# Reordering the last two rounds of a convolutional feed-forward stage, and its hand-over to the next stage

**Profile.** One profiled execution on the slowest core, in us unless ns is written; L12 is line 12 of the kernel. 1 busy time (PEld: TensorE's weight loads), 2 busy tenths in 40 slices (PEclk: granted clock), 3 DMA queues, 4 the chain that ended last, 5 costly groups with the idle time before them and its releaser, 6 DMA issues.

```text
span 1500.0 us, 31317 instructions
## 1 busy us (share of the span) xinstructions
PE 1437.2 (96%) x12748; PEld 1305.6 (87%) x12748; DVE 950.1 (63%) x1272; ACT 679.4 (45%) x858; POOL 165.2 (11%) x185
## 2 busy tenths in 40 slices
PE   6999989999899999998899999999999999999997
PEld 3877679999799998997888999989999899899996
DVE  2655566666755557585568655575565768865556
ACT  4444554545443445753335434453434466533432
POOL 1341023231000003004300000000000012000000
PEclk8999989999999999999999999999999999999999
DMA  9965356666466664430015666657666344476662
GB/s 366 342 229 225 113 158 187 193 179 194 132 185 188 184 190 124 156 126 31 32 59 151 192 188 185 190 158 210 185 187 191 127 149 160 141 217 188 185 187 91
DMA packets 297973, 257.75 MB, mean 172 GB/s; under 512 B 7072, under 2 KB 274336, under 8 KB 294816
## 3 DMA queue, kind: packets, MB, share of 16 engines
q1 hardware_dynamic: 297888, 256.49, 55.2%
HBM read 255.42 MB, written 1.05 MB: 171 GB/s over the span
## 4 chain that ended last, share of the span: by engine, by line
PE 48%; DVE 5%; ACT 2%; issue 1%; DVEq 0%; ACTq 0%
PE ps L140 14%; PE ps L141 14%; PE ps L142 14%; PE ps L1992 3%; ACT arena L448 1%; DVE stats L330 1%; DVE arena L328 1%; PE ps L1983 0%; DVE arena L405 0%; PE ps L378 0%; PE ps L2468 0%; DVE a_parts L2690 0%; DVE gate_m L2293 0%; PE ps L2456 0%; DVE x_tok L353 0%
## 5 line engine op out<-in xcount | busy, mean ns | idle before, releaser
L140 PE MATMUL ps<-actT,a_parts 128*128 128x256 f32 x2176 | 613.8, 282 | 14.3 <-DVE actT L410 6.0
L141 PE MATMUL ps<-actT,a_parts 128*128 128x256 f32 x2176 | 609.5, 280 | 0.0
L142 PE MATMUL ps<-actT,a_parts 128*128 128x256 f32 x2176 | 609.1, 280 | 0.0
L140 PEld LDWEIGHTS ps<-actT,a_parts 128*128 128x128 f32 x2176 | 411.2, 189 | 26.0 <-issue 11.1
L141 PEld LDWEIGHTS ps<-actT,a_parts 128*128 128x128 f32 x2176 | 411.1, 189 | 4.2
L142 PEld LDWEIGHTS ps<-actT,a_parts 128*128 128x128 f32 x2176 | 411.2, 189 | 0.0
L1125 DVE TENSOR_TENSOR a_parts<-a_raw,a_parts 128x2048 fp32r<-128x2048 f32 x100 | 239.6, 2396 | 57.2 <-ACT a_parts L1122 56.9
L1122 ACT ACTIVATE a_parts<-a_raw 128x2048 fp32r<-128x2048 f32 x100 | 190.3, 1903 | 0.0
L1139 DVE TENSOR_TENSOR b_parts<-b_raw,b_parts 128x1024 fp32r<-128x1024 f32 x72 | 88.2, 1225 | 160.5 <-ACT b_parts L1136 160.5
L1136 ACT ACTIVATE b_parts<-b_raw 128x1024 fp32r<-128x1024 f32 x90 | 95.3, 1059 | 171.1 <-PE ps L142 171.1
L142 PE MATMUL ps<-b_parts,hid 128*128 128x512 f32 x400 | 158.3, 396 | 0.0
(11 more groups left out here) (358 smaller groups left out, 1723.4 us busy)
## 6 DMA issues: line engine op xcount, KB each, us to landing
a_raw<-in_ffn_w_gate SPq DMA_DIRECT2D x88, 512.0 KB, 3.9
a_raw<-in_ffn_w_up SPq DMA_DIRECT2D x88, 512.0 KB, 5.1
b_raw<-in_ffn_w_down SPq DMA_DIRECT2D x88, 512.0 KB, 3.2
arena<-in_mod_w SPq DMA_DIRECT2D x24, 1024.0 KB, 8.4
a_raw<-in_f_up_w SPq DMA_DIRECT2D x44, 512.0 KB, 5.0
b_raw<-in_f_down_w SPq DMA_DIRECT2D x22, 512.0 KB, 3.2
a_raw<-in_rwkv_w_in SPq DMA_DIRECT2D x10, 1024.0 KB, 5.2
a_raw<-in_sb_w_in SPq DMA_DIRECT2D x10, 1024.0 KB, 5.0
```

The lines of the kernel that those rows point to most:

```text
L140: pe.matmul(out, lhs[0], rhs[0], start=start, stop=False)
L141: pe.matmul(out, lhs[0], rhs[1], start=False, stop=False)
L142: return pe.matmul(out, lhs[1], rhs[0], start=False, stop=stop)
```

**Old kernel.**

| what | value |
|---|---|
| median time | 1498.46 us |
| the profiled execution's own time | 1501.71 us |
| its span in the trace | 1500.0 us |
| mean granted TensorE clock | 0.983 |
| busy: PE, PEld, DVE, ACT, POOL | 96%, 87%, 63%, 45%, 11% |
| granted clock in each of seven stretches from 355 to 406 us | 1.00 |
| up matmuls in steady work | one of 0.28 us starts every 0.12 us |
| down matmuls in steady work | one of 0.40 us starts every 0.23 us |
| end of the convolutional stage, PE busy in 382 to 388 us | 3.87 us of 6.00 |

**Computes.**

```python
def causal_dwconv(x, w):      # y_t = sum_k w_k x_{t-K+1+k}, one filter of 3 taps for each channel
    ...
def conv_ffn(h, w_up, dw_w, dw_b, w_down):
    u = causal_dwconv(h @ w_up, dw_w) + dw_b      # (256, 2*2816)
    gt, v = jnp.split(u, 2, axis=-1)
    return (jax.nn.silu(gt) * v) @ w_down         # (256, 1024)

# first block, its end
y = conv_ffn(h, f_up_w[i], f_dw_w[i], f_dw_b[i], f_down_w[i])
x = x + gt_f * rmsnorm(y, norm_post_ffn[i])
# second block, its start: x goes, unnormed, into a second feed-forward
x = layer_norm(ALPHA * x + 0.5 * swiglu(x, ffn1_w_gate[i], ffn1_w_up[i], ffn1_w_down[i]), ...)
```

**Change tried.** In the convolutional stage only:

- ScalarE's loop ends one round earlier, and its last two rounds are written out with the steps in another order: up-weight splits come before down-weight splits and before Silu. tile_act is cut into tile_in (newest tap) and tile_silu, tile_dve into tile_conv and tile_gate, so that a split can stand between them.
- VectorE does the low split of the next stage's first weights inside the last round, and takes over a low split of down weights that GpSimd did.
- An up waits for the convolution of the tile two before (conv_done), and no longer for its hidden tile (h_done).
- The last down blocks go in pairs: the accumulator blocks 0 and 1 tile by tile, then blocks 2 and 3; turn_tokens(0) comes behind all of them and not ahead of the last block.
- A Sqrt of one column ahead of the squares has the table of roots loaded there; the sum of the squares goes ahead of the second gated half.
- The tokens' high parts are all made by ScalarE in larger pieces and the low parts by VectorE; keep_busy is 8 there, it was 4.

```diff
+        def whole_act(act):
+            for h, ks in enumerate(QUADS):
+                act.wait_ge(token_turned[1], h + 1)
+                act.activation(actT[:, 0, ks, SECOND], turned_tok[:, 1, ks], ACT.Copy).then_inc(token_hi[1], 1)
+
+        def whole_dve(dve):
+            for h, ks in enumerate(QUADS):
+                dve.wait_ge(token_hi[1], h + 1)
+                dve.tensor_tensor(actT[:, 1, ks, SECOND], turned_tok[:, 1, ks], actT[:, 0, ks, SECOND].bitcast(F32),
+                                  ALU.subtract).then_inc(token_lo[1], 2 - h)
...
+            def tile_silu(act, q, j):
+
+                act.wait_ge(conv_done, j * 2 + (c0 + q + 1))
+                act.activation(cg[:, q], cg[:, q], ACT.Silu).then_inc(gated, 1)
...
             def up_pe(pe, q, j):
                 first = isinstance(j, int) and j == 0
                 pe.wait_ge(ring_a.lo_done, j * 2 + (sa + q + 1))
-                if not first:
+                if not first and conv:
+                    pe.wait_ge(conv_done, j * 2 + (c0 + q - 1))
+                elif not first:
                     pe.wait_ge(h_done, j * 2 + (h0 + q - 1))
...
                     turn_tokens(pe, got, 1)
-                    keep_busy(pe, 4)
+                    keep_busy(pe, 4 if got_norm is not None else 8)
...
-                late = [(block, tile) for block in BLOCKS for tile in tiles if (block, tile) not in early]
+                if conv:
+                    late = [(block, tile) for tile in tiles[2:] for block in BLOCKS[:2]]
+                    late += [(block, tile) for block in BLOCKS[2:] for tile in tiles[2:]]
...
-                    if (t, n) == BLOCKS[3] and tile == tiles[2] and not last:
+                    if (t, n) == BLOCKS[3] and tile == tiles[2] and not last and not conv:
                         turn_tokens(pe, hand, 0)
...
+                if conv:
+                    turn_tokens(pe, hand, 0)
                 if not last:
                     keep_busy(pe, 14)
...
+                if conv:
+                    split_a(act, None, 0, BODY - 2)
+                    tile_act(act, 1, BODY - 3)
+                    split_b(act, None, 0, BODY - 2)
+                    split_a(act, None, 1, BODY - 2)
+                    tile_act(act, 0, BODY - 2)
+                    split_a(act, None, 0, BODY - 1)
+                    split_b(act, None, 1, BODY - 2)
+                    tile_in(act, 1, BODY - 2)
+                    split_a(act, None, 1, BODY - 1)
+                    tile_silu(act, 1, BODY - 2)
+                    tile_in(act, 0, BODY - 1)
                     ring_a.split_hi(act, next_a)
+                    tile_silu(act, 0, BODY - 1)
+                    tile_in(act, 1, BODY - 1)
+                    split_b(act, None, 0, BODY - 1)
+                    split_b(act, None, 1, BODY - 1)
+                    tile_silu(act, 1, BODY - 1)
...
+                    act.activation(stats[:, 0, 15:16], eps[:, 0:1], ACT.Sqrt)
                     square(0)
                     root(0)
                     square(1)
                     root(1)
-                    tokens_act(act, hand, 0, yb, None)
+                    act.wait_ge(token_turned[0], 2 * hand + 2)
+                    act.activation(actT[:, 0, :, FIRST], turned_tok[:, 0], ACT.Copy).then_inc(token_hi[0], 1)
...
-                    split_b(None, pool, 0, BODY - 1)
...
+                if conv:
+                    tile_conv(dve, 1, BODY - 2)
+                    split_a(None, dve, 1, BODY - 1)
+                    tile_gate(dve, 1, BODY - 2)
+                    tile_dve(dve, 0, BODY - 1)
+                    ring_a.split_lo(dve, next_a)
+                    dve.wait_ge(ring_b.lo_done, sb_ + NF - 2)
+                    tile_conv(dve, 1, BODY - 1)
+                    split_b(None, dve, 0, BODY - 1)
+                    tile_gate(dve, 1, BODY - 1)
+                    split_b(None, dve, 1, BODY - 1)
...
                         for n in range(2):
                             dve.wait_ge(sum_ready[t], n + 1)
+                            if n == 1:
+                                dve.tensor_tensor(stats[:, t, 8:9], stats[:, t, 6:7], stats[:, t, 7:8], ALU.add)\
+                                   .then_inc(stat_out[t], 1)
...
                     gated_y(0)
                     updated(0)
-                    ring_a.split_lo(dve, next_a)
                     gated_y(1)
                     updated(1)
+                    dve.wait_ge(token_hi[0], 1)
+                    dve.tensor_tensor(actT[:, 1, :, FIRST], turned_tok[:, 0], actT[:, 0, :, FIRST].bitcast(F32),
+                                      ALU.subtract).then_inc(token_lo[0], 3)
```

More of the change, by code:

```diff
@@ L386, in tokens_act @@
             act.wait_ge(token_turned[t], 2 * i + 2)
[L387 to L393, removed]
+            w, src = slice(t * P, (t + 1) * P), token_view(yb, t)
+            for k in range(4, KD):
+                ins = act.activation(src[:, k], turned_tok[:, t, k], ACT.Identity, bias=col("ln_b", norm * KD + k),
+                                     scale=col("ln_g", norm * KD + k))
+            act_steps.step(act, ins)
             act.activation(actT[:, 0, 4:KD, w], src[:, 4:KD], ACT.Copy).then_inc(token_hi[t], 1)
@@ L401, in tokens_dve @@
                 pair = slice(k, k + 2)
[L402 to L408, removed]
+                for c in range(k, k + 2):
+                    ins = dve.tensor_scalar(token_view(yb, t)[:, c], turned_tok[:, t, c],
+                                            col("ln_g", norm * KD + c), col("ln_b", norm * KD + c), ALU.mult, ALU.add)
+                dve_steps.step(dve, ins)
+                src = token_view(yb, t)[:, pair]
                 dve_steps.step(dve, dve.tensor_copy(actT[:, 0, pair, w], src))
@@ L411, in tokens_dve @@
                                   ALU.subtract).then_inc(token_lo[t], 1)
-            src = (turned_tok[:, t] if norm is None else token_view(yb, t))[:, 4:KD]
-            dve.wait_ge(token_hi[t], i + 1)
+            src = token_view(yb, t)[:, 4:KD]
+            dve.wait_ge(token_hi[t], i + 2)
             dve.tensor_tensor(actT[:, 1, 4:KD, w], src, actT[:, 0, 4:KD, w].bitcast(F32),
@@ L469, in norm_dve_side @@
             first_lo(dve, yb, ACT_COLS).then_inc(token_lo[0], 1)
+        SECOND = slice(P, 2 * P)
+        QUADS = (slice(0, 4), slice(4, KD))
+        def whole_act(act):
[7 more added lines that the diff above has]
+                                  ALU.subtract).then_inc(token_lo[1], 2 - h)
         def take_tokens(i, yb, norm):
             def on_act(act):
-                tokens_act(act, i, 1, yb, norm)
+                if norm is None:
+                    whole_act(act)
+                else:
+                    tokens_act(act, i, 1, yb, norm)
             def on_dve(dve):
                 if norm is None:
-                    tokens_dve(dve, i, 0, yb, norm)
-                tokens_dve(dve, i, 1, yb, norm)
+                    whole_dve(dve)
+                else:
+                    tokens_dve(dve, i, 1, yb, norm)
             return on_act, on_dve, i, norm
@@ L1152, in first_splits, with tile_in @@
                         ring_b.split_lo(dve, gb + 1)
-            def tile_act(act, q, j):
+            def tile_in(act, q, j):
                 first = isinstance(j, int) and j == 0
@@ L1166, in tile_act @@
                     ins.then_inc(conv_in, 1)
[L1167 to L1171, removed]
                 else:
                     act.activation(cg[:, q], gate, ACT.Silu).then_inc(gated, 1)
+            def tile_silu(act, q, j):
+                act.wait_ge(conv_done, j * 2 + (c0 + q + 1))
+                act.activation(cg[:, q], cg[:, q], ACT.Silu).then_inc(gated, 1)
+            def tile_act(act, q, j):
+                tile_in(act, q, j)
+                if conv:
+                    tile_silu(act, q, j)
             def col_at(name, i, j):
@@ L1179, in col_at, with tile_conv, tile_dve, tile_gate @@
                 return par[:, bass.ds(j * 2 + (first_col[name] + i), 1)]
-            def tile_dve(dve, q, j):
+            def tile_conv(dve, q, j):
                 n = f0 + per * q
                 gate, up = ps[:, 4 + q, 0:SEQ], ps[:, 4 + q, SEQ:2 * SEQ]
-                if conv:
[L1186 to L1198, removed]
+                dve.wait_ge(conv_in, j * 2 + (c0 + q + 1))
+                for back in (1, 2):
+                    for buf, src, half in ((cg, gate, 0), (cu, up, NF)):
+                        w = col_at("f_dw_w", (2 - back) * 2 * NF + half + q, j)
+                        if back == 2:
+                            dve.wait_ge(f_step, j * (2 * per) + (n + (1 if half == 0 else 2)))
+                        ins = dve.scalar_tensor_tensor(buf[:, q, back:SEQ], src[:, 0:SEQ - back], w,
+                                                       buf[:, q, back:SEQ], ALU.mult, ALU.add)
+                        if back == 1:
+                            ins.then_inc(f_step, 1)
+                ins.then_inc(conv_done, 1)
```

(58 more changed lines are left out.)

**Effect.** Change in run time: -0.28%.

The changed kernel takes 1497.33 us, the median of 10 runs (1492.21 to 1500.44). The kernel before, run 10 times beside it, has a median of 1501.13 us (1498.33 to 1504.03). The ratio is 0.9972, with a 95% interval from 0.9961 to 0.9983: the change makes the kernel faster by 0.28%, which is 4.2 us of 1501.13 (the two medians themselves are 3.8 us apart). The direction is as forecast.

What follows compares the result with a forecast made beforehand. TensorE was taken to bound the kernel there, at full clock; 5.46 us idle plus about 0.7 us refills, less 1.06 us dummy matmuls, gave about 5.1 us gained, forecasting 1493.3 us, range 1491.6 to 1495.8 us.

Steps and rivals of the forecast that it cites:

- TensorE's waits behind the last tiles: End of the stage: idle of 0.47 us for last down weights, 1.97 us for x_tok, 1.51 us for split tokens would go.
- the up stalls: TensorE's 0.76 and 0.75 us for low splits of the last two up weights would go, as splits start before Silu.
- the down splits: Last rounds: splits of down weights start before Silu and land before TensorE needs them, removing a 0.47 us wait.
- the sum: Hand-over to the next stage: 5.46 us idle plus about 0.7 us refills, against 1.06 us dummy matmuls: about 5.1 us gained.
- its unlikely other side: Next stage's first weights land late, Silu and last convolution wait, TensorE starves, clock drops: near 1502 us; slower 0.03.
- the wait for the tokens: TensorE's 1.51 us behind the second transposes and dummy matmuls would go, larger token casts hiding behind eight dummy matmuls.
- the refills: Refilling TensorE's matmul pipeline after each of five stalls costs 0.1 to 0.2 us, together about 0.7 us saved.
- dummy matmuls: Behind the second transposes: four more on TensorE cost 1.06 us, counted against the gain.
- The idle fields: TensorE's five waits between about 355 and 398 us: 0.76 + 0.75 + 0.47 + 1.97 + 1.51 = 5.46 us, nearly all removed.

Runs made afterwards that it cites:

- run 10: Not a run label: the kernel before, unchanged, was run 10 times beside the changed kernel; median 1501.13 us.

**Why the prediction was right in its direction and wrong in its range.**

**The main cause of the gain: the end of the stage.** The prediction said that TensorE's waits behind the last tiles would go. They did: the new end alone, on the old rounds, shortens the stretch of the trace from the last rounds to the next stage's first Silu from 49.17 to 46.12 us, and with both parts it is 45.22 us. The new rounds on the old end gave no gain that could be measured (1501.56 us against 1500.92 us for the kernel before beside it). The timed gain of the whole change, 0.28%, is 4.2 us. Within the end, the paired down blocks with the transposes behind them are worth 2.08 us in one execution: with them alone undone TensorE again stood 1.03 us for x_tok and had three matmuls less to fill the wait for the last down weights.

**Right: the up stalls go.** The up splits were to land before TensorE needs them. The 0.76 and 0.75 us stalls vanish, and the part up to the first down matmul of round 9 falls from 21.31 to 19.40 us, in all six kernels with the new rounds.

**Wrong: the down splits were to land in time too.** This is the step of the mechanism that failed, and the reason why the stretch is only 3.95 us shorter, where the sum said 5.1 us. TensorE waits 0.95 and 0.60 us for them, where it waited 0.47 us. The prediction named the mechanism only as its unlikely other side, a late load of the next stage's first weights that holds a Silu and, through VectorE's order, the last convolution. It happened in a mild form. ScalarE stood 2.66 us for the load. With this load issued ahead of the last down weights and nothing else altered, the wait was gone and the stretch fell from 45.22 to 43.14 us. So the late load takes 2.08 us off the gain of the stretch in these executions, and up to about 0.7 us less in others (an estimate: with the loads in the same order ScalarE waited 1.93 to 2.66 us in five profiles). It isn't the only way out: with the load as late as ever, and the next stage's low split of 2.29 us moved behind the down splits, the stretch was 43.17 us. The delay needs both in a row. TensorE's clock did not fall here, other than in the forecast's unlikely side: the granted clock from 355 to 398 us is 1.00.

**Why the load was late.** Before the change it landed 2.5 us ahead of ScalarE's copy, after it 2.66 us behind the place where ScalarE was ready for it. More than half of the difference comes from the asking side: counted from the start of the stretch ScalarE wants the weights at 15.03 us, where it wanted them at 17.95 us, as the copy now stands ahead of a Silu and the up stalls are gone. The rest is the load itself, which lands 2.1 us later, 1.4 us of it by a later issue. It was issued at 365.69 us, behind the load of the last down weights, whose buffer GpSimd gave free at 364.95 us. The change made GpSimd's split begin later, as ScalarE now does an up split ahead of that tile's down split. The split was also longer, 3.56 us against 2.49 us. It started while VectorE was in the middle of a subtraction (360.40 to 362.69 us), and ended at 364.95 us; where GpSimd was first, before the change, VectorE's own subtraction took 2.88 us instead of 2.29 us. The Trainium skill, "SBUF — State Buffer", section "Who interferes with whom", says that a VectorE instruction with two SBUF inputs and a GpSimd instruction that reads SBUF contend for one shared port, and that the later one waits until the first is done. By that rule the trace agrees to about 0.2 us: the one that came second ended 2.26 us (GpSimd) and 2.15 us (VectorE) behind the first, where it takes 2.49 and 2.29 us alone.

**Wrong in two more terms: what removes the wait for the tokens, and the refills.** The prediction booked 1.51 us of waiting as removed by the new casts, for 1.06 us of dummy matmuls. With the old splits and four dummies put back in the changed kernel, the wait was only 0.32 us and the end of the stage 0.32 us shorter than with the new ones. So other parts of the change had removed most of the wait. Moving VectorE's low split of 2.28 us out from between the two token tiles' updates was not enough: with the new rounds and the whole old end that split was gone from there, and the wait was still 1.51 us. What differs between these two kernels is the rest of the new end: the paired blocks with the first transposes behind them, the earlier table load and the earlier sums. With it VectorE began the old casts 0.96 us ahead of the second transposes, without it 0.44 us behind their start, as before the change. Which of these parts does it was not tried.

The refills were booked at 0.7 us for five stalls. With the next stage's load in time no wait is left, and the stretch shrinks by 49.17 - 43.14 = 6.03 us, where the sum said 5.1 us. The idle fields are 5.46 us of that, and the four more dummy matmuls cost 1.95 - 1.06 = 0.89 us, so about 1.5 us are left for the refills (an estimate by difference, 0.3 us each). That the measured 3.95 us of the stretch come within 1.2 us of the sum is in part luck: with the refills and the dummy matmuls the sum was 0.9 us too low, which hides that much of the 2.08 us that the late load costs.

**Wrong: the time that the sum was taken from.** 1498.46 us was a median of three runs, and the kernel before has 1501.13 us over the ten runs beside the changed kernel, 2.7 us more. A gain of 5.2 us from there is 1495.9 us, already outside the range, 1491.6 to 1495.8 us. Of the 4.0 us between the forecast 1493.3 and the measured 1497.33 us, 2.7 us are this shift, and the other 1.4 us are the gain that is missing (5.2 us forecast, 3.8 us between the two medians of ten). The range was missed by 1.5 us, less than the shift.

**What to carry to other kernels.**

When a step is moved up in an engine's program, ask what now stands in front of the others if its data comes late: a wait for a load ahead of a Silu is passed on to every engine that needs the Silu. Check the load's place in its queue too, since a load can wait for a buffer that only its predecessor needs. Moving work on an engine ahead also moves the time at which it wants its data, so compare when the load lands with when it is now asked for. A wait that a part of a change seems to remove may be removed by another part; put the part back alone before it is kept, above all where it was paid for with extra work.

**What the runs showed that was not expected.**

The same instructions take a different time from run to run, long before the changed stage. The stretch from the last rounds to the next stage's first Silu starts anywhere from 350.84 to 355.86 us in the profiles of eight kernels. The difference is there at the start of the convolutional stage, whose first newest tap lies at 201.08 to 205.96 us, and none of the edits touches what runs ahead of it. Behind the stretch the rest of the span is 1094.5 to 1097.8 us. Two windows of the kernel before, and then of the changed kernel with the load issued earlier:

```profile
core 0: us, PE busy (x) PEld busy (x) DVE busy (x) ACT busy (x) POOL busy (x), PEclk, DMA share, GB/s
150.00:160.00 10.00, 10.00 (x24) 6.08 (x23) 8.05 (x12) 6.21 (x10) 0.00 (x0) 0.66 0.06 17
190.00:200.00 10.00, 6.55 (x25) 5.68 (x26) 5.53 (x12) 4.98 (x8) 0.00 (x0) 0.50 0.19 45
```

```profile
core 0: us, PE busy (x) PEld busy (x) DVE busy (x) ACT busy (x) POOL busy (x), PEclk, DMA share, GB/s
150.00:160.00 10.00, 10.00 (x43) 6.72 (x42) 9.06 (x13) 6.95 (x11) 0.00 (x0) 1.00 0.17 68
190.00:200.00 10.00, 7.67 (x48) 6.80 (x49) 5.82 (x9) 5.95 (x8) 1.29 (x1) 0.83 0.29 87
```

The granted clock of 150 to 160 us is 0.66 in the one and 1.00 in the other, and from 190 to 200 us 0.50 and 0.83; the execution with the higher clock there is 3 us ahead at the start of the stretch (351.38 against 354.35 us). What decides between them was not tried. The spread is as large as the gain under study, so a difference of this size is read from a stretch of the trace or from many runs, and three runs are not enough to anchor a range of 4 us.
